# A transformer-block kernel's even mixer: a_gate, b_gate and the pooled jobs in another order, and layer norm's mean summed in pieces

### What is the reference?

```python
p = jnp.einsum("btd,dn->btn", h, w_in)
a_val, a_glu, a_gate, b_val, b_gate = jnp.split(
    p, [W_CONV, 2 * W_CONV, 3 * W_CONV, 3 * W_CONV + W_POOL], axis=-1)
u = a_val * jax.nn.sigmoid(a_glu)
u = causal_depthwise_conv(u, conv_w, conv_b)
u = jax.nn.silu(layernorm(u, ln_g, ln_b))
ya = u * jax.nn.silu(a_gate)
d = multiscale_pool_diff(b_val).reshape(bsz, t, POOL_GROUPS, POOL_GW)
d = jnp.einsum("btgc,gce->btge", d, pool_w.astype(jnp.float32)) + pool_b.astype(jnp.float32)
yb = (d.reshape(bsz, t, W_POOL) * pool_scale.astype(jnp.float32)).astype(h.dtype)
yb = yb * jax.nn.silu(b_gate)
y = jnp.concatenate([ya, yb], axis=-1)
return jnp.einsum("btn,nd->btd", y, w_out)
```

### What does the change do?

Another order, a mean in four pieces, and squares on ACT.

The order becomes val_glu and b_val (as before), a_gate 0 to 7, b_gate 0 to 7, pool 0 to 7. One econv step follows each job from the sixth on (val_glu 5), so that econv 31 stands behind b_gate 4. The split of yb trails the pooled jobs by two. The mean of layer norm is summed by a new step `lnm`, two chunks at a time: behind econv 9, 17 and 25, and the last two chunks behind pool 7. DVE's `ln` subtracts the mean from PSUM; ACT copies nothing any more, but makes the 8 squares (`lsq`). `lnv` stands behind even_yb 1 (before: even_yb 2).

```diff
-    for job in first + jobs["b_gate"] + pool[0:4] + a_gate[0:4] + pool[4:8] + a_gate[4:8]:
+    for n, job in enumerate(first + a_gate + jobs["b_gate"] + pool):
...
-        columns += {"pool": 2, "b_val": 10}.get(job[1], 8)
-        if columns >= 40 and conv < min(32, (columns - 12) // 10):
-            for _ in range(2 if job[1] in ("b_val", "a_gate") else 1):
-                if conv < min(32, (columns - 12) // 10):
-                    out.append(("econv", conv))
-                    conv += 1
+        if n >= 5 and conv < 32:
+            out.append(("econv", conv))
+            conv += 1
+            if conv in (10, 18, 26):
+                out += [("lnm", conv // 8 * 2 - 2), ("lnm", conv // 8 * 2 - 1)]
...
-        if job[1] == "a_gate":
-            out += [("split", "yb", 2 * (job[2] // 4 * 2 + job[2] % 4 // 2) + job[2] % 2)]
-    out += [("econv", n) for n in range(conv, 32)]
-    out += [("ln",)] + even_yb[0:3] + [("lnv",)] + even_yb[3:5]
+        elif job[1] == "pool" and job[2] >= 2:
+            out.append(("split", "yb", job[2] - 2))
+    out += [("split", "yb", 6), ("split", "yb", 7)]
+    out += [("lnm", 6), ("lnm", 7), ("ln",)] + [("lsq", c) for c in range(8)]
+    out += even_yb[0:2] + [("lnv",)] + even_yb[2:4]
     for c in range(8):
-        out += ([even_yb[5 + c // 2]] if c in (0, 2, 4) else []) + [("lnout", c)]
+        out += ([even_yb[4 + c // 2]] if c % 2 == 0 else []) + [("lnout", c)]
...
-                elif k == "ln":
-                    ps = take(s)
-                    act.activation(root[:, 1, :], ps, ACT.Copy).then_inc(read["mean", "A"], 1); note(read["mean", "A"])
+                elif k == "lsq":
+                    c = s[1]
+                    act.wait_ge(sem("lsub"), c + 1)
+                    act.activation(A(SQ + c), A(AC + c), ACT.Square).then_inc(sem("lsq_ready"), 1); note(sem("lsq_ready"))
...
                 elif k == "ln":
-                    was_read(dve, s)
+                    ps = take(s)
                     for c in range(8):
-                        ins = dve.tensor_tensor(A(AC + c), A(AC + c), root[:, 1, :], ALU.subtract)
-                    link(ins)
-                    for c in range(8):
-                        dve.tensor_tensor(A(SQ + c), A(AC + c), A(AC + c), ALU.mult).then_inc(sem("lsq_ready"), 1); note(sem("lsq_ready"))
+                        dve.tensor_tensor(A(AC + c), A(AC + c), ps, ALU.subtract).then_inc(sem("lsub"), 1); note(sem("lsub"))
+                    settle()
+                    dve.nop().then_inc(read["mean", "D"], 1); note(read["mean", "D"])
...
+                elif k == "lnm":
+                    c = s[1]
+                    key = ("ln",)
+                    if c == 0:
+                        readers_done(pe, key)
+                    pe.wait_ge(sem("econv_done"), c + 1)
+                    mm = pe.matmul(slot(key), mean_d[:, :], A(AC + c), start=(c == 0), stop=(c == 7),
+                                   skip_group_check=True)
+                    if c == 7:
+                        mm.then_inc(filled["mean"], 1)
```

More of the change, by code:

```diff
@@ L219, in schedule @@
     LATE_EVEN, done = val_glu[0:6], -1
-    conv, columns = 0, 0
-    for job in first + jobs["b_gate"] + pool[0:4] + a_gate[0:4] + pool[4:8] + a_gate[4:8]:
+    conv = 0
+    for n, job in enumerate(first + a_gate + jobs["b_gate"] + pool):
         out.append(job)
@@ L232, in schedule @@
                 done += 1
-        columns += {"pool": 2, "b_val": 10}.get(job[1], 8)
-        if columns >= 40 and conv < min(32, (columns - 12) // 10):
-            for _ in range(2 if job[1] in ("b_val", "a_gate") else 1):
-                if conv < min(32, (columns - 12) // 10):
-                    out.append(("econv", conv))
-                    conv += 1
+        if n >= 5 and conv < 32:
[3 more added lines that the diff above has]
+                out += [("lnm", conv // 8 * 2 - 2), ("lnm", conv // 8 * 2 - 1)]
         if job[1] == "b_val":
             out.append(("winsum", job[2]))
-        if job[1] == "a_gate":
-            out += [("split", "yb", 2 * (job[2] // 4 * 2 + job[2] % 4 // 2) + job[2] % 2)]
-    out += [("econv", n) for n in range(conv, 32)]
-    out += [("ln",)] + even_yb[0:3] + [("lnv",)] + even_yb[3:5]
+        elif job[1] == "pool" and job[2] >= 2:
+            out.append(("split", "yb", job[2] - 2))
+    out += [("split", "yb", 6), ("split", "yb", 7)]
+    assert conv == 32
+    out += [("lnm", 6), ("lnm", 7), ("ln",)] + [("lsq", c) for c in range(8)]
+    out += even_yb[0:2] + [("lnv",)] + even_yb[2:4]
     for c in range(8):
-        out += ([even_yb[5 + c // 2]] if c in (0, 2, 4) else []) + [("lnout", c)]
+        out += ([even_yb[4 + c // 2]] if c % 2 == 0 else []) + [("lnout", c)]
         if c >= 3:
@@ L338, in psum_tenants @@
         elif k == "ln":
-            add("mean", s, "A")
+            add("mean", s, "D")
         elif k == "lnv":
@@ L1677, in _ @@
                               skip_group_check=True).then_inc(filled["mean"] if c == 15 else sem("ysum_done"), 1)
-                elif k in ("ln", "lnv"):
+                elif k == "lnm":
[8 more added lines that the diff above has]
+                        mm.then_inc(filled["mean"], 1)
+                elif k == "lnv":
                     readers_done(pe, s)
-                    if k == "ln":
-                        pe.wait_ge(sem("econv_done"), 8)
                     for c in range(8):
[L1684 to L1687, removed]
+                        pe.wait_ge(sem("lsq_ready"), c + 1)
+                        mm = pe.matmul(slot(s), mean_d[:, :], A(SQ + c), start=(c == 0), stop=(c == 7))
                     mm.then_inc(filled["mean"], 1)
```

### What does the profiler show before the change?

One profiled execution on the slowest core, in us unless ns is written; L12 is line 12 of the kernel. 1 busy time (PEld: TensorE's weight loads), 2 busy tenths in 40 slices (PEclk: granted clock), 3 DMA queues, 4 the chain that ended last, 5 costly groups with the idle time before them and its releaser, 6 DMA issues. The chain is left out here.

```text
span 1165.3 us, 21433 instructions
## 1 busy us (share of the span) xinstructions
PE 1078.4 (93%) x8189; PEld 1006.8 (86%) x8189; DVE 758.8 (65%) x1506; ACT 597.2 (51%) x1188; POOL 600.3 (52%) x453
## 2 busy tenths in 40 slices
PE   8899999999999989999999999989997879866886
PEld 8699978988889979999999999989887779655886
DVE  8859586666553245864855533369999795675964
ACT  4345667666664467644455543443334354656442
POOL 3546344445544477555344443386775654542661
PEclk9989999999999989999999999999999888888998
DMA  8224333333234423245455555544443324333342
GB/s 304 92 91 145 112 107 105 113 128 109 91 110 145 145 76 107 91 156 185 162 181 185 182 182 179 168 161 165 162 150 124 125 91 143 112 102 108 120 142 73
DMA packets 43445, 158.08 MB, mean 136 GB/s; under 512 B 4944, under 2 KB 4944, under 8 KB 43088
## 3 DMA queue, kind: packets, MB, share of 16 engines
q1 hardware_dynamic: 43200, 156.69, 39.8%
q10 hardware_dynamic: 144, 0.03, 0.0%
HBM read 155.65 MB, written 1.05 MB: 134 GB/s over the span
## 5 line engine op out<-in xcount | busy, mean ns | idle before, releaser
L1731 PE MATMUL p_proj<-arena_r,ring_hi 128*128 128x256 f32 x2208 | 661.5, 300 | 28.8 <-POOL ring_lo L548 11.1
L1732 PE MATMUL p_proj<-arena_r,ring_hi 128*128 128x256 f32 x2208 | 630.9, 286 | 0.0
L1733 PE MATMUL p_proj<-arena_r,ring_lo 128*128 128x256 f32 x2208 | 630.3, 285 | 0.0
L548 POOL TENSOR_TENSOR ring_lo<-ring,ring_hi 128x1024 fp32r<-128x1024 f32 x182 | 438.3, 2410 | 349.4 <-ACT ring_hi L877 348.5
L1731 PEld LDWEIGHTS p_proj<-arena_r,ring_hi 128*128 128x128 f32 x2208 | 429.1, 194 | 48.4 <-issue 28.3
L1732 PEld LDWEIGHTS p_proj<-arena_r,ring_hi 128*128 128x128 f32 x2208 | 430.0, 195 | 7.9 <-issue 6.0
L1733 PEld LDWEIGHTS p_proj<-arena_r,ring_lo 128*128 128x128 f32 x2208 | 429.5, 195 | 0.0
L877 ACT ACTIVATE ring_hi<-ring 128x1024 fp32r<-128x1024 f32 x276 | 290.4, 1053 | 118.8 <-PE p_proj L1733 117.8
L548 DVE TENSOR_TENSOR ring_lo<-ring,ring_hi 128x1024 fp32r<-128x1024 f32 x94 | 119.6, 1272 | 67.4 <-ACT ring_hi L877 65.9
L653 POOL TENSOR_TENSOR sbuf_s<-sbuf_s,srow 128x256 f32<-128x256 f32 (+1 forms) x48 | 41.8, 870 | 83.1 <-DVE srow L1301 58.5
L1720 PE MATMUL p_proj<-arena,ring 128*128 128x256 f32 x208 | 59.3, 436 | 24.9 <-issue 12.0
(11 more groups left out here) (274 smaller groups left out, 1243.0 us busy)
## 6 DMA issues: line engine op xcount, KB each, us to landing
ring<-w_stream SPq DMA_DIRECT2D x289, 512.0 KB, 3.3
arena<-w_tok SPq DMA_DIRECT2D x1, 1632.0 KB, 13.4
arena<-x_t SPq DMA_DIRECT2D x4, 256.0 KB, 4.9
arena<-w_cmp SPq DMA_DIRECT2D x1, 1024.0 KB, 15.3
out_t<-arena SPq DMA_DIRECT2D x4, 256.0 KB, 2.4
par<-cols SPq DMA_DIRECT2D x1, 323.0 KB, 3.0
row<-rows ACTq DMA_DIRECT2D x1, 32.0 KB, 3.2
```

Source lines behind the costliest of these rows:

```text
L548: return eng.tensor_tensor(ring_lo[:, u % RING, :, :].rearrange("p k n -> p (k n)"), ring[:, u % RING, :, :].rearrange("p k n -> p (k n)") ...
L1731: pe.matmul(slot(s)[:, 0:S], w_hi, hi, start=(c == 0), stop=False)
L1732: pe.matmul(slot(s)[:, 0:S], w_hi, lo, start=False, stop=False)
L1733: mm = pe.matmul(slot(s)[:, 0:S], w_lo, hi, start=False, stop=(c == n - 1))
```

### What were the times without the change?

| | us |
|---|---|
| median of 3 runs (1164.32 to 1165.55) | 1165.42 |
| the profiled execution's own time | 1167.06 |
| its span (first to last instruction) | 1165.3 |
| PE busy in the span | 1078.4 |
| DVE / ACT / POOL busy | 758.8 / 597.2 / 600.3 |

### Faster or slower?

The edit saved 0.65% of the run time.

| | before | after |
|---|---|---|
| median of 4 runs each (us) | 1164.97 | 1157.55 |
| ratio, 95% interval | | 0.9935, 0.9908 to 0.9962 |
| profiled execution, its span | 1167.06, 1165.3 | 1156.35, 1154.6 |
| val_glu 0's first matmul starts | 764.68 | 762.94 |
| the matmuls of the squares end | 934.8 | 923.90 |

The change made the kernel 7.4 us (0.65%) faster, where 7.3 had been forecast (1158.1 us). The spans of the two profiled executions lie 10.7 apart, but 1.75 of that came ahead of the mixer: a stretch at half clock near 57 us lasted 10.2 us before and 6.8 after, in work that is not changed. So I measure from V, the start of val_glu 0's first matmul in the same trace. From V to the end of even_ya 0 it is 198.9 before and 191.0 after: 7.85 sooner. Another 1.1 lies behind, where one of the stretches at half clock is 6.8 instead of 10.2 us long.

The account below looks back on a forecast made before the run. DVE sets the pace up to 914.7 us, then layer norm's serial chain until even_ya 0. Last gate or pooled multiply 2.7 later, the stretch behind 9.2 less, tail 0.8 less: 7.3 sooner, 1158.1 us, range 1152.5 to 1164.

Parts of the forecast that it names:

- two of its three terms: Terms to even_ya 0's end: DVE's last step 2.7 later, from there to the last square's matmul 9.2 less, tail 0.8 less.
- Start of the convolution, +3.8: DVE waits for val_glu 5 first: econv 1 starts 3.8 later, the delay stays, first gate at 854.9 instead of 852.73.
- Gates: DVE needs 3.78 per gate with a step; slots hold PE some 0.9 per job at no cost; lnm is covered.
- Half clock in the gates (a rival): PE falls to half clock for ten gate jobs, losing 9 on the chain against 7.3 gained: 1167.1, no change; chance 0.08.
- Pooled jobs: Behind b_gate 7, now uncovered: DVE's last pooled multiply at about 917.4, yb's last part at 919.6.
- the slower rival: Pooled stretch becomes the bound: eight multiplies held 2.56 each, even_ya 0 ends 3.1 later, 1168.5; chance 0.10.
- The term of +2.7: DVE's last gate or pooled multiply comes 2.7 later, at 917.4 instead of 914.7.
- Subtraction, 3.4: Layer norm's eight subtractions, with an operand in PSUM, aren't held by POOL: 3.4 instead of 9.39, upper bound 9.4.
- The mean's 6.63: The mean's matmuls on PE ahead of layer norm's subtraction, 6.63 before, are gone from the chain.
- Clock, 1.7: PE has little to do from 906 to 919, so 1.7 is charged for half clock behind it; bounds 0 and 2.9.
- From the last pooled multiply to the end of the squares' matmuls: This stretch shrinks from 20.1 to 10.9, 9.2 less; squares' matmuls end at 928.3.
- Tail, 28.0: From the squares' matmuls to even_ya 0's end: 28.0 instead of 28.8, bounds 27 and 28.8.

Follow-up runs that it names:

- sub_sbuf: Changed kernel, but ACT copies the mean to SBUF and DVE subtracts from there instead of from PSUM; 1157.82 us, ratio 0.9921.
- both_dve: Changed kernel, but DVE makes the squares behind the subtraction, and the mean is copied by ACT and subtracted from SBUF; 1162.12 us, ratio 0.9968.
- squares_dve: Changed kernel, but DVE instead of ACT makes the 8 squares, behind the subtraction, which still reads PSUM; 1159.35 us, ratio 0.9934.
- rinv_psum: Changed kernel, with the inverse of the deviation written to PSUM, so the 8 multiplies behind it have one operand there; 1154.98 us, ratio 0.9895.
- tail_old: Changed kernel, with lnv behind even_yb 2 again and the old places of the even_yb jobs among the lnout steps; 1160.46 us, ratio 0.9944.
- tail_shift: tail_psum, with each of the last four even_yb jobs behind a pair of lnout steps instead of ahead of it; 1151.37 us, ratio 0.9868.
- early_start: Changed kernel, with the convolution one job earlier: econv 0 behind val_glu 4 instead of val_glu 5; 1156.75 us, ratio 0.9926.
- after_again: The changed kernel itself, unedited, run again beside the others; 1157.98 us, ratio 0.9923 to the kernel before on the same chip.
- tail_psum: rinv_psum, with ACT's tanh of lnout also written to PSUM, so both DVE steps of each lnout have an operand there; 1152.30 us, ratio 0.9880.
- ln_only: Kernel before, with only the new layer norm: mean summed two chunks at a time, subtracted from PSUM, squares on ACT; 1163.37 us, ratio 0.9967.
- order_only: Changed kernel's order of jobs and convolution steps, lnv behind even_yb 1, but layer norm as in the kernel before; 1162.74 us, ratio 0.9965.
- mean_one: Changed kernel, with the mean summed in one piece behind pool 7, all of lnm 0 to 7 there; 1156.76 us, ratio 0.9912.

### Why was the prediction right, step by step?

The time was right, and so was the sign of two of its three terms; the terms themselves are off by 0.9 to 2.1 us and partly cancel. That 7.3 met 7.4 so closely is luck: the two traces lie 7.85 apart in the mixer and 1.1 more behind it, and on a second chip the gain was 9.1. Measured from V in both traces:

- **Start of the convolution, +3.8:** econv 1 began 3.2 later (26.3 behind V instead of 23.1). The first gate came 1.0 later instead of 2.2, since the openings of the pairs met POOL otherwise. That the delay stays to the end was wrong in its reason: without it the last gate waits for PE.
- **Gates:** the pace of 3.78 held. PE waited for its slots, but by 0.68 and only in front of the last six of the 16 jobs (from b_gate 2 on), where most had been named. lnm 4 made PE wait 1.7, covered as said.
- **Half clock in the gates (a rival):** fell. Six waits of 0.7 in a row ran at a granted 1.00. In sub_sbuf and both_dve one stretch of 3.4 us at half clock did come in the gates, behind lnm 4's wait of 1.75; it cost nothing at the end of sub_sbuf's squares (161.1). The rule that the prediction cited from the Trainium skill (TensorE: Matmul & The Clock Gate, "A second HAM failure mode: psum-queue depth-cycling") did not show itself behind these waits.
- **Pooled jobs:** from the last gate to the last pooled multiply 10.7 (904.23 less 0.98, to 913.98); 10.8 was forecast. The multiplies were held no longer than forecast, so the slower rival fell too. The term of +2.7 was +1.0, by the start.
- **Subtraction, 3.4:** 2.73. Right as an instruction (it stays so beside POOL), not the cause of the gain by itself: the bound in the prediction, that an old subtraction would put all behind it 3.5 later, didn't hold, because ACT's squares keep POOL idle at just that moment; with POOL at work it cost 2.8 (both_dve against squares_dve). The prediction looked at who reads the operands, and not at what the moved squares do to ACT's weight units and so to POOL.
- **The mean's 6.63:** named as gone. The chain is shorter without it, but with yb's parts late the mean in one piece was covered as well.
- **Clock, 1.7:** the stretch at 914.7 ran at 0.51, the level of 1.2 GHz. In four runs with the same program up to there (rinv_psum, tail_old, tail_shift, and early_start, which differs only in the convolution's start) it ran at 1.00, in after_again and tail_psum at half clock as in after; against rinv_psum and tail_shift the squares' matmuls of after end 0.95 later. The mis-size is 0.75.
- **From the last pooled multiply to the end of the squares' matmuls:** 9.9 against the 10.9 forecast, mostly that.
- **Tail, 28.0:** 30.1, the term that failed, by 2.1. The step "Half of that at most could go; PE, with a job more to do, gets back less" had the sign wrong. tail_old and ln_only have the old places and 28.8, the six with the new places and nothing else in the tail changed (order_only, sub_sbuf, squares_dve, both_dve, early_start, mean_one) 29.7 to 30.2. The tail is a chain of eight multiplies, 16 lnout steps and the weight units between them; one job more among them adds its addition, its unit and its remainder, and the last lnout step ends 25.3 behind the start of the first multiply instead of 24.0 in tail_old. Which of the three sets the 1.3 no run separates. That two fewer steps follow the last addition brought nothing. How long POOL holds these steps counts for more: 4.5 of the 30.1 us went with that (25.5 in tail_psum).

In sum: DVE's last step +1.0 instead of +2.7, the stretch behind it -10.1 instead of -9.2, the tail +1.3 instead of -0.8: -7.85, before rounding, instead of -7.3.

### What carries over to other kernels?

Before crediting a cheaper instruction with a gain, ask what else the edit does to the engine that was in its way: here two parts of the change removed the same 3 us, one by not having to wait for POOL and one by keeping POOL idle, and a third part, the mean in pieces, the one with the most code, removed nothing. When DVE and POOL work side by side, look for DVE rows whose longest is some 2 us over their median, and put one operand in PSUM where a bank is free: it cut the tail by 4.5 us with a few lines. And a job that is moved across a serial chain takes its weight unit and its addition with it into that chain.

### What did the runs show of the hardware?

- A DVE instruction with one operand in PSUM is not held by POOL also where its result goes to PSUM: one of tail_psum's lnout steps took 0.43 at 937.55, while POOL ran from 936.52 to 938.93. And the inversion takes 1.76 to either memory.
- The hold lasts as long as what POOL is running. In the tail of after three remainders held one of the eight multiplies each, for 1.79, 2.64 and 2.60 us; the gap of 0.48 us between the second and the third let one free multiply (0.41) through, the gap of 0.16 between the first two none. In the kernel before a gap of 0.22 let one through, twice.
- The same program at the same place was granted 0.83 over 10 us in some executions (after, after_again, tail_psum) and 1.00 in others (rinv_psum, tail_shift), at the price of 0.95 us.
